# Experts' weights of a streaming-encoder trunk: 4 KB rows to 64 partitions in place of 1 and 2 KB rows to 128

**Profile.** The page is one execution under the profiler, slowest core; times in us unless marked ns, Lnnn a source line. Parts: engine busy times, 40 slices in busy tenths (PEclk is TensorE's granted clock), DMA queues, the critical chain, the costliest instruction groups (busy, mean ns, idle before and its releaser), DMA issues. The chain is left out here.

```text
span 1091.6 us, 14209 instructions
## 1 busy us (share of the span) xinstructions
PE 864.2 (79%) x4696; PEld 706.6 (65%) x4696; DVE 640.4 (59%) x1170; ACT 522.3 (48%) x810; POOL 180.0 (16%) x167
## 2 busy tenths in 40 slices
PE   5995999989359998960899999788977399899910
PEld 5995877877247777750688998445656377677700
DVE  6325676565638888775614532344266368788827
ACT  4232454555137877763316642232224168787722
POOL 1400001112111212213510000000212112122115
PEclk8998698889569999995899999689897599999965
DMA  9931000102619999998115223500105359999651
GB/s 280 230 98 39 21 1 23 40 1 68 242 48 305 345 346 351 341 332 294 44 43 174 78 78 126 202 20 20 58 29 191 121 187 359 336 340 342 233 212 78
DMA packets 138817, 182.18 MB, mean 167 GB/s; under 512 B 15488, under 2 KB 100688, under 8 KB 138752
## 3 DMA queue, kind: packets, MB, share of 16 engines
q1 hardware_dynamic: 118432, 128.02, 36.2%
q0 software_dynamic: 13824, 32.04, 8.5%
q10 hardware_dynamic: 6496, 21.30, 5.1%
HBM read 170.42 MB, written 27.39 MB: 181 GB/s over the span
## 5 line engine op out<-in xcount | busy, mean ns | idle before, releaser
L1855 PE MATMUL bank<-w_hi,xT_hi 128*128 128x512 f32 (+1 forms) x712 | 292.4, 411 | 27.3 <-DVE xT_lo L1571 20.9
L1856 PE MATMUL bank<-w_hi,xT_lo 128*128 128x512 f32 (+1 forms) x712 | 281.4, 395 | 0.0
L1857 PE MATMUL bank<-w_lo,xT_hi 128*128 128x512 f32 (+1 forms) x712 | 281.1, 395 | 0.0
L1451 DVE TENSOR_TENSOR w_lo<-w_raw,w_hi 128x1024 fp32r<-128x1024 f32 x182 | 210.8, 1220 | 25.2 <-ACT w_hi L972 24.9
L972 ACT ACTIVATE w_hi<-w_raw 128x1024 fp32r<-128x1024 f32 x182 | 180.8, 1058 | 20.3 <-DMA w_raw<-in_moe_w_up_dram 17.1
L1855 PEld LDWEIGHTS bank<-w_hi,xT_hi 128*128 128x128 f32 x712 | 140.0, 197 | 63.1 <-issue 21.9
L1857 PEld LDWEIGHTS bank<-w_lo,xT_hi 128*128 128x128 f32 x712 | 138.7, 195 | 29.3
L1856 PEld LDWEIGHTS bank<-w_hi,xT_lo 128*128 128x128 f32 x712 | 140.0, 197 | 25.2
L1234 DVE TENSOR_TENSOR w_lo<-w_raw,w_hi 128x1024 fp32r<-128x1024 f32 x63 | 79.9, 1313 | 86.9 <-ACT w_hi L869 86.9
L1855 PE MATMUL bank<-xT_hi,w_hi 128*128 128x264 f32 x304 | 88.7, 292 | 5.5 <-DVE xT_lo L1240 4.8
L1857 PE MATMUL bank<-xT_lo,w_hi 128*128 128x264 f32 x304 | 88.2, 290 | 0.0
(11 more groups left out here) (261 smaller groups left out, 1178.9 us busy)
## 6 DMA issues: line engine op xcount, KB each, us to landing
w_raw<-in_moe_w_gate_dram SPq DMA_DIRECT2D x128, 256.0 KB, 4.8
w_raw<-in_moe_w_up_dram SPq DMA_DIRECT2D x128, 256.0 KB, 7.5
w_raw<-in_moe_w_down_dram SPq DMA_DIRECT2D x128, 256.0 KB, 5.7
w_raw<-in_gla_w_in_dram SPq DMA_DIRECT2D x48, 256.0 KB, 5.1
arena<-y_d ACTq DMA_DIRECT2D x16, 512.0 KB, 7.5
w_raw<-in_attn_w_in_dram SPq DMA_DIRECT2D x24, 256.0 KB, 5.5
h_d<-zrow ACTq DMA_DIRECT2D x10, 512.0 KB, 2.6
w_raw<-in_attn_w_out_dram SPq DMA_DIRECT2D x16, 256.0 KB, 9.0
```

The lines of the kernel that those rows point to most:

```text
L1451: nc.vector.tensor_tensor(w_lo[:, s, :], w_raw[:, s, :], w_hi[:, s, :].bitcast(F32), ALU.subtract).then_inc(lo_done, 1)
L1855: nc.tensor.matmul(acc, a_hi, b_hi, start=first, stop=False)
L1856: nc.tensor.matmul(acc, a_lo, b_hi, start=False, stop=False)
L1857: return nc.tensor.matmul(acc, a_hi, b_lo, start=False, stop=last)
```

**Starting point.**

- time, median of 3 runs: 1096.73 us (1093.08 to 1097.42)
- span of the profiled execution: 1091.6 us
- TensorE (PE) busy: 864.2 us, 79%
- VectorE (DVE) busy: 640.4 us, 59%
- ScalarE (ACT) busy: 522.3 us, 48%
- DMA: 182.18 MB in 138817 packets, mean 167 GB/s
- the two stretches of experts: about 320 to 490 us and 880 to 1040 us

**Task.**

```python
D_MODEL = 1024; N_EXPERTS = 16; TOP_K = 2; D_EXPERT = 256; DEPTH = 2
for i in range(DEPTH):
    mix = sliding_sink_attention(...) if i % 2 == 0 else gla_mixer(...)
    h = layer_norm(DEEPNORM_ALPHA * h + mix, ln_g[i, 0], ln_b[i, 0])
    # hier_moe: weight and expert of the two best experts per token -> combine (tokens x 16)
    hid = jax.nn.silu(jnp.einsum('td,edf->tef', t, w_gate)) * jnp.einsum('td,edf->tef', t, w_up)
    y = jnp.einsum('tef,efd->td', hid * combine[:, :, None], w_down)
    h = layer_norm(DEEPNORM_ALPHA * h + y, ln_g[i, 1], ln_b[i, 1])
```

**Modification.** A unit of gate and up weights held two blocks of 128 contraction rows, gate beside up: partition p held rows p and 128 + p of the pair, in pieces of 1 KB. Now a unit is fetched from gate alone or up alone, and partition p holds four of the eight consecutive rows 8p to 8p + 7, which lie together in memory (4 KB). The splits write a gate unit and an up unit interleaved over the two slots of a pair, so that TensorE finds gate beside up as before; it waits for pairs of units, and a slot is overwritten only when its pair has been used. The tokens' transposes take every eighth column to match. The two transfers of a unit now cover 64 partitions each, of gate, up and down weights alike, where they covered 128 partitions each before. The low-rank unit of GLA is cut in two, so that the second layer's experts start on an even slot.

```diff
--- before.py
+++ after.py
@@ -63,7 +63,7 @@
 U_MOE0 = 20
 U_GV = U_MOE0 + 6 * NE
 U_GL = U_GV + 8
-U_GR = U_GL + 9
+U_GR = U_GL + 10
 U_GO = U_GR + 8
 U_MOE1 = U_GO + 8
 U_END = U_MOE1 + 6 * NE
@@ -230,11 +230,12 @@
                 k = u - U_AO
                 return attn_w_out[0][k * P:(k + 1) * P, :], None
             g = u - U_GL
-            if g == 0:
-                return gla_w_in[0][:, GLA_LOW:GLA_LOW + RANK].rearrange("(k p) c -> p k c", p=P), (KD, P)
+            if 0 <= g < 2:
+                low = gla_w_in[0][4 * g * P:4 * (g + 1) * P, GLA_LOW:GLA_LOW + RANK]
+                return low.rearrange("(k p) c -> p k c", p=P), (4, 256)
             if U_GL < u < U_GR:
 
-                c = (g - 1) % 2 * GH * DK + (g - 1) // 2 * DK
+                c = (g - 2) % 2 * GH * DK + (g - 2) // 2 * DK
                 return gla_w_in[0][:, c:c + P].rearrange("(k p) c -> p k c", p=P), (KD, P)
             if u < U_GO:
 
@@ -507,18 +508,20 @@
             def load_gu(l, s, e, j, ready):
 
                 sp.wait_ge(lo_done, ready)
-                dst = w_raw[:, s, :].rearrange("p (k m c) -> p k m c", k=2, m=2)
-                for m, w in enumerate((moe_w_gate, moe_w_up)):
-                    src = w[l].rearrange("e d f -> (e d) f")[bass.ds(e * D + 2 * j * P, 2 * P), :]
-                    sp.dma_start(dst[:, :, m, :], src.rearrange("(k p) c -> p k c", p=P)).then_inc(raw_landed[s], 16)
+                w = (moe_w_gate, moe_w_up)[j % 2]
+                src = w[l].rearrange("e d f -> (e d) f")[bass.ds(e * D, D), :].rearrange("(p k) c -> p k c", k=KD)
+                dst = w_raw[:, s, :].rearrange("p (k c) -> p k c", k=4)
+                for h in range(2):
+                    p = slice(h * 64, h * 64 + 64)
+                    sp.dma_start(dst[p], src[p, 4 * (j // 2):4 * (j // 2) + 4, :]).then_inc(raw_landed[s], 16)
 
             def load_dn(l, s, e, f, ready):
 
                 sp.wait_ge(lo_done, ready)
                 down = moe_w_down[l].rearrange("e f d -> (e f) d")
                 for h in range(2):
-                    src = down[bass.ds(e * FE + f * P, P), h * 512:h * 512 + 512]
-                    sp.dma_start(w_raw[:, s, h * 512:h * 512 + 512], src).then_inc(raw_landed[s], 16)
+                    src = down[bass.ds(e * FE + f * P + 64 * h, 64), :]
+                    sp.dma_start(w_raw[64 * h:64 * h + 64, s, :], src).then_inc(raw_landed[s], 16)
 
             def load_moe(l):
                 u0 = (U_MOE0, U_MOE1)[l]
@@ -748,14 +751,28 @@
 
             return (zrow[:, 0, :], zrow[:, 1, :], prob_at[:, 0:D], prob_at[:, D:2 * D], v_at[:, 0:D])[i]
 
+        def gate_up_unit(u):
+
+            r = u - (U_MOE0 if u < U_GV else U_MOE1)
+            return 0 <= r < 6 * NE and (r < RING or (r - RING) % 6 >= 2) and r < 6 * NE - KF
+
+        def gate_up_part(w, s):
+
+            pair = w[:, s - s % 2:s - s % 2 + 2, :].rearrange("p a (k m c) -> p (a k) m c", k=2, m=2)
+            return pair[:, :, s % 2, :]
+
         def raw_unit(u):
 
             raw = w_raw[:, u % RING, :]
-            return raw.rearrange("p (k f c) -> p f k c", k=KD, f=2) if u < U_K else raw
+            if u < U_K:
+                return raw.rearrange("p (k f c) -> p f k c", k=KD, f=2)
+            return raw.rearrange("p (k c) -> p k c", k=4) if gate_up_unit(u) else raw
 
         def split_unit(w, u):
 
             s = u % RING
+            if gate_up_unit(u):
+                return gate_up_part(w, s)
             if u >= U_K:
                 return w[:, s, :]
             pair = w[:, s - u % 2:s - u % 2 + 2, :]
@@ -777,10 +794,10 @@
             elif u < U_GL:
 
                 eng.wait_ge(gv_full, 9 + (u - U_GV) // 4)
-            elif u == U_GL:
+            elif u < U_GL + 2:
                 eng.wait_ge(glow_full, 1)
             elif u < U_GR:
-                eng.wait_ge(qk_full, u - U_GL)
+                eng.wait_ge(qk_full, u - U_GL - 1)
             elif u < U_GO:
                 eng.wait_ge(gv_full, 14 + 4 * ((u - U_GR) // 4))
             elif u < U_MOE1:
@@ -865,7 +882,7 @@
                 act.wait_ge(raw_landed[s], 32 * (u // RING + 1))
                 if u >= RING:
 
-                    unit_used(act, u - RING)
+                    unit_used(act, (u | 1 if gate_up_unit(u) else u) - RING)
                 nc.scalar.activation(split_unit(w_hi, u), raw_unit(u), ACT.Copy).then_inc(hi_done, 1)
 
             def x_hi(i):
@@ -968,8 +985,8 @@
                 r = RING + 6 * b + j
                 s = (u0 + r) % RING
                 act.wait_ge(raw_landed[s], 32 * ((u0 + r) // RING + 1) + 96 * turn[0])
-                ahead_used(act, l, b, j)
-                nc.scalar.activation(w_hi[:, s, :], w_raw[:, s, :], ACT.Copy).then_inc(hi_done, 1)
+                ahead_used(act, l, b, j | 1 if gate_up_unit(u0 + r) else j)
+                nc.scalar.activation(split_unit(w_hi, u0 + r), raw_unit(u0 + r), ACT.Copy).then_inc(hi_done, 1)
 
             def moe_act(l, u0):
                 NT = len(moe_tiles(l))
@@ -1112,6 +1129,7 @@
             nc.scalar.activation(gl_t[0:RANK, :].rearrange("p (h n) -> p h n", h=2), bank[0:RANK, 6:8, 0:HALF],
                                  ACT.Copy).then_inc(glow_out, 1)
             split_hi(U_GL + 8)
+            split_hi(U_GL + 9)
             act.wait_ge(gprm, 32)
             for h in range(GH):
 
@@ -1446,9 +1464,9 @@
 
             def lo_ahead(u0, b, j):
                 r = RING + 6 * b + j
-                s = (u0 + r) % RING
-                dve.wait_ge(hi_done, u0 + r + 1 + 24 * turn[0])
-                nc.vector.tensor_tensor(w_lo[:, s, :], w_raw[:, s, :], w_hi[:, s, :].bitcast(F32),
+                u = u0 + r
+                dve.wait_ge(hi_done, u + 1 + 24 * turn[0])
+                nc.vector.tensor_tensor(split_unit(w_lo, u), raw_unit(u), split_unit(w_hi, u).bitcast(F32),
                                         ALU.subtract).then_inc(lo_done, 1)
 
             def first_max(v, m, c, oh):
@@ -2028,7 +2046,7 @@
                     if b:
                         pe.wait_ge(x_lo_done, NE * l + B(b))
                     for k in range(KD):
-                        last = nc.tensor.transpose(ps_t[:, k, :], xg[:, b % 2, k * P:(k + 1) * P], ident[:])
+                        last = nc.tensor.transpose(ps_t[:, k, :], xg[:, b % 2, k:D:KD], ident[:])
                     last.then_inc(xt_full, 1)
 
                 def gate_up(b, r):
@@ -2038,7 +2056,8 @@
                     c = slice((b % 2) * P, (b % 2) * P + P)
                     for j in range(4):
                         s = (u0 + r + j) % RING
-                        pe.wait_ge(lo_done, u0 + r + j + 1 + 24 * turn[0])
+                        if j % 2 == 0:
+                            pe.wait_ge(lo_done, u0 + r + j + 2 + 24 * turn[0])
                         for i in range(2):
                             k = 2 * j + i
                             w = slice(512 * i, 512 * i + 512)
@@ -2148,11 +2167,11 @@
 
 
             pe.wait_ge(gv_out, 10)
-            pe.wait_ge(lo_done, U_GL + 1)
+            pe.wait_ge(lo_done, U_GL + 2)
             for h in range(2):
                 for k in range(KD):
-                    c, s = slice(h * HALF, (h + 1) * HALF), U_GL % RING
-                    w = slice(k * P, (k + 1) * P)
+                    c, s = slice(h * HALF, (h + 1) * HALF), (U_GL + k // 4) % RING
+                    w = slice(k % 4 * 256, k % 4 * 256 + P)
                     last = three(ps_y[:, h, 0:HALF], w_hi[:, s, w], w_lo[:, s, w], xT_hi[:, k, c], xT_lo[:, k, c],
                                  k == 0, k == KD - 1)
             last.then_inc(glow_full, 1)
@@ -2167,7 +2186,7 @@
                 last.then_inc(gate_full, 1)
                 for i in range(2):
 
-                    u = U_GL + 1 + 2 * h + i
+                    u = U_GL + 2 + 2 * h + i
                     pe.wait_ge(lo_done, u + 1)
                     if h:
                         pe.wait_ge((qd_done, dec_done)[i], h)
```

**Estimate beforehand.** It took full transfers and a nearly full TensorE to bound the experts; slower half-partition writes, 2.3 us more for each of 28 experts, gave +65 us, the main term behind 1160 us, range 1080 to 1270.

**Outcome.** Slower: a run takes 10.5% more time than it did.

The kernel after takes 1212.43 us (1209.0 to 1213.74) against 1097.08 us before, a ratio of 1.1048 with a 95% interval of 1.1012 to 1.1083. It is 115 us slower.

What follows compares the result with a forecast made beforehand.

Steps and rivals of the forecast that it cites:

- The transfers bound the stretches of experts, so a lower rate passes through whole: Both stretches of experts: transfers full, DMA share 1.00 at 344 and 338 GB/s, so the rate has no slack.
- Writing one half of the partitions at a time costs rate; put at 275 GB/s, a fifth less, 2.3 us per expert, +65 us: Expert weight transfers: writing 64 partitions, engines may collide; estimated 275 GB/s, 2.3 us more for each of 28 experts, +65 us.
- Its period of 9.9 us: One expert's step before the change: 46 products and transposes, 93 fitting into 20 us, so about 9.9 us.
- The transposes of every eighth column might add up to 35 us: Token transposes: 8 loads of 140 ns at double length add at most 1.1 us per expert, some 35 us.
- Waiting for pairs costs little: TensorE's waits for pairs of units: little cost, as the units were split an expert earlier; no size given.
- At most 17 us, likelier half, is to be won if the halves do no harm, ending near 1086 us: Experts: if successive halves overlap, 4 KB rows feed ScalarE earlier and TensorE loses its gaps; near 1086 us; faster 0.27.

**Why the prediction was right in direction and too small in size.**

The main cause: when transfers write the lower or the upper 64 partitions as one contiguous block, most packets in their queue take far longer, and the loops over experts have no slack in their transfers. With 64 rows of 4 KB to a transfer as in after, but sent to every second partition, on an otherwise unchanged kernel, the time falls from 1212.4 to 1087.7 us and the rate rises from 242 to 362 GB/s. The median 4 KB packet takes 274 ns in the first and 159 ns in the second. It is the destination and not the rows of HBM: with the kernel before given transfers of 64 rows for the down weights alone, the same rows took 1199.4 us into contiguous halves and 1093.4 us into every second partition.

- *The transfers bound the stretches of experts, so a lower rate passes through whole.* Right. Before, the DMA share was 1.01 at 346 GB/s in the first loop; after, 0.99 at 242 GB/s, an expert takes 14.4 us in place of 10.5, and the two loops together lengthen by 115.6 us of the span's 119.8.
- *Writing one half of the partitions at a time costs rate; put at 275 GB/s, a fifth less, 2.3 us per expert, +65 us.* The rate does fall, and the term was mis-sized. It fell by 30% (346 to 242) and an expert takes 3.9 us more; over the 30 steps that is the 116 us. The same sum with 242 GB/s for the 275 (3.15 MB in 13.0 us, 0.8 us for the rest, less 9.9 us) gives 3.9 us per expert too, 109 us over its 28 experts. Its period of 9.9 us was that of one full window; over the whole loop it was 10.5 us. The forecast of 1160 us was 52 us too low for this reason. That 1212 us lay inside the range says little, as 1080 to 1270 us held a gain as well as a large loss: the 275 GB/s was a guess, and it gave little more than half of the loss. Nothing in the profile before could give the size, since none of its streams of weights is written by halves. Nor is it the number of 64 that costs, as every second partition runs at full rate; it is the contiguous half, as the prediction had it.
- *The transposes of every eighth column might add up to 35 us.* They add none. Their stationary loads did grow from 140 to 190 ns, but the transposes stayed at 272 to 274 ns each, and the kernel that keeps them and the pairs, but writes all 128 partitions with each transfer, takes 1093.4 us, 1.001 of before.
- *Waiting for pairs costs little.* Right, by the same run.
- *At most 17 us, likelier half, is to be won if the halves do no harm, ending near 1086 us.* The halves do harm, so this case did not come; the kernel with every second partition shows what it would have been worth: 0.9932 of before, and by the medians 5.9 us less (1093.6 to 1087.7). ScalarE's wait for weights, 8.7 us in 120 before, is 0.0 there, and TensorE is busy 113.4 us of 120 and not 111.3. With TensorE so nearly full, there is little more for longer rows to bring.

The Trainium skill (SBUF — State Buffer, Door 1: The DMA port swizzle) has the port chosen by bits of the partition number, with partitions 0 to 63 on 8 of 16 ports and 64 to 127 on the other 8. By that rule halves should be slow and every second partition, which reaches all 16 ports, should not, and the runs agree in both. Its measured ratio for a 1 MiB transfer, 196 to 328 GB/s, is 0.60; here it was 242 to 362, 0.67.

Which DMA engine writes which partitions isn't in the trace, so that the engines meet in pairs at a port is argued from the doubled packets (159 to 319 ns at the ninetieth percentile) and not shown. It may not be all of it either, as in the two mixed streams a tenth of the 4 KB packets took 386 or 395 ns and more, some 2.5 times the usual. Open, too, is why a mixture costs more than its share of bytes. With gate and up (two thirds) by halves and down at full width the kernel took 1254.1 us, 42 us more than with halves throughout; with down alone (one third) by halves 1199.4 us, and there 31% of the gate and up packets, whose transfers cover all partitions, were slow. That engines which lag in a half meet others already in the next, full-width transfer would do it, but no run separates that.

The lower granted clock of TensorE in the first loop of after (0.84 on average, before 0.99) is seen together with its waits. From 360 to 380 us it is 0.76, a mean of pieces at 2.4 and at 1.2 GHz, where TensorE was busy 12.0 us, and 1.00 before, where it was busy 18.95 us. It isn't what bounds the loops: the DMA share is 0.99 over the same 120 us, in which TensorE stands idle for 26.8 us waiting for the gating product (before 3.1 us). No run changes the clock alone.

**What to carry to other kernels.**

Look at which partitions one transfer writes before looking at the length of its rows: in this kernel 64 rows of 4 KB per transfer gave times 125 us apart by `slice(64h, 64h + 64)` against `slice(h, 128, 2)`. When a long row forces a transfer into fewer partitions, spread these over the whole range, and do it for all transfers of a stream, as a third of the bytes by halves cost 106 of the 115 us. A DMA share of 1.00 says only that the engines are occupied; read it with the GB/s beside it and with the time of a packet of given length.

**What the runs showed of the hardware that was not expected.**

- Without halves, the median packet takes 46 ns for 1 KB, 84 ns for 2 KB and 159 ns for 4 KB, which is 22, 24 and 26 GB/s for an engine. From 1 and 2 KB rows to 4 KB the stream gained 346 to 362 GB/s, and the kernel 0.7%.
- The slowing by halves spreads to full-width packets that share the queue. With two thirds of the experts' bytes by halves the kernel was slower (1254.1 us) than with all of them (1212.4 us), and with one third it was nearly as slow (1199.4 us).
- Loading a stationary operand of 128 x 128 float32 from every eighth column took 190 ns and not 140, with no effect on the transposes behind it (274 and 272 ns).
- A change whose cost lies wholly in the transfers raised TensorE's busy time from 864.2 to 901.9 us, with the same 4696 instructions: its products ran longer at a lower granted clock (0.835 over the span, before 0.871), 430 ns on average for the first of three and not 411.
